# Gate matrix with float32 one-hots, a 5 to 3 split of the weighting and one eviction per group; gate loads of two groups and a row ring of four in the expert loop

## The diff under test

hot2 becomes float32 with the same layout and form as hot1. GpSimd weights five tokens of each group and ScalarE three. The two evictions of a group become one of 1,024 elements, written with the tokens innermost. TensorE waits once per group for the eviction of two groups earlier, and signals once. ScalarE's part of the stage is unrolled and no longer in a hardware loop. In the expert loop one gate load of twice the bytes serves two groups, and the row ring has four tiles for five.

```diff
-RING = 5
+RING = 4
...
-        key1, key2, gate = sb("gm_key1", [P, DT]), sb("gm_key2", [P, DT], BF16), sb("gm_gate", [P, DT])
+        key1, key2, gate = (sb(f"gm_{x}", [P, DT]) for x in ("key1", "key2", "gate"))
         turned_in = (key1, key2, gate)
-        iota2 = sb("gm_iota", [P, NK, G8], BF16)
         hot1, wgt = sb("gm_hot1", [P, 2, G8, NK]), sb("gm_wgt", [P, 2, G8, NK])
-        hot2 = sb("gm_hot2", [P, 2, NK, G8], BF16)
+        hot2 = sb("gm_hot2", [P, 2, G8, NK])
...
-                dve.tensor_copy(iota2[:], iota.unsqueeze(2).broadcast_to([P, NK, G8]))
...
+        BYPOOL = 5
+        NG8 = DT // G8
         with nc.Block() as block:
...
+            def one_hots(dve, g, q, first):
+                cols = bass.ds(G8 * g, G8)
+                if not first:
+                    dve.wait_ge(weighted, g - 1)
+                    dve.wait_ge(last_weighted, g - 1)
+                dve.tensor_tensor(hot2[:, q], iota.unsqueeze(1).broadcast_to([P, G8, NK]),
+                                  key2[:, cols].unsqueeze(2).broadcast_to([P, G8, NK]),
+                                  ALU.is_equal).then_inc(hot2_made, 1)
+                if not first:
+                    dve.wait_ge(used, g - 1)
+                dve.tensor_tensor(hot1[:, q], iota.unsqueeze(1).broadcast_to([P, G8, NK]),
+                                  key1[:, cols].unsqueeze(2).broadcast_to([P, G8, NK]),
+                                  ALU.is_equal).then_inc(hot1_made, 1)
+
+            def weigh_most(pool, g, q, first):
+                cols = bass.ds(G8 * g, BYPOOL)
+                pool.wait_ge(hot2_made, g + 1)
+                if not first:
+                    pool.wait_ge(used, g - 1)
+                pool.tensor_tensor(wgt[:, q, 0:BYPOOL], hot2[:, q, 0:BYPOOL],
+                                   gate[:, cols].unsqueeze(2).broadcast_to([P, BYPOOL, NK]),
+                                   ALU.mult).then_inc(weighted, 1)
+
+            def multiply(pe, g, q, first):
+                pe.wait_ge(hot1_made, g + 1)
+                pe.wait_ge(weighted, g + 1)
+                pe.wait_ge(last_weighted, g + 1)
+                if not first:
+                    pe.wait_ge(copied, g - 1)
+                for i in range(G8):
+                    mm = pe.matmul(m.ps[:, 2 * q + i // 4, (i % 4) * P:(i % 4) * P + P], hot1[:, q, i, :],
+                                   wgt[:, q, i, :], start=True, stop=True)
+                mm.then_inc(used, 1)
 
...
-                def group(g, first, q):
-                    cols = bass.ds(G8 * g, G8)
-                    if not first:
-                        dve.wait_ge(weighted, g - 1)
-                        dve.wait_ge(last_weighted, g - 1)
-
-                    dve.tensor_tensor(hot2[:, q], iota2[:], key2[:, cols].unsqueeze(1).broadcast_to([P, NK, G8]),
-                                      ALU.is_equal).then_inc(hot2_made, 1)
-                    if not first:
-                        dve.wait_ge(used, 2 * (g - 1))
-                    dve.tensor_tensor(hot1[:, q], iota.unsqueeze(1).broadcast_to([P, G8, NK]),
-                                      key1[:, cols].unsqueeze(2).broadcast_to([P, G8, NK]),
-                                      ALU.is_equal).then_inc(hot1_made, 1)
-
...
+                for g in range(2):
+                    one_hots(dve, g, g % 2, True)
+                with dve.Fori(1, NG8 // 2) as i:
+                    for q in range(2):
+                        one_hots(dve, 2 * i + q, q, False)
...
-                def group(g, first, q):
-                    cols = bass.ds(G8 * g, G8 - 2)
-                    pool.wait_ge(hot2_made, g + 1)
-                    if not first:
-                        pool.wait_ge(used, 2 * (g - 1))
-                    pool.tensor_tensor(wgt[:, q, 0:G8 - 2], hot2[:, q, :, 0:G8 - 2].rearrange("p n t -> p t n"),
-                                       gate[:, cols].unsqueeze(2).broadcast_to([P, G8 - 2, NK]),
-                                       ALU.mult).then_inc(weighted, 1)
...
-                    for b in range(2):
-                        if not first:
-                            pe.wait_ge(copied, 2 * (g - 2) + b + 1)
-                        for i in range(4):
-                            mm = pe.matmul(m.ps[:, 2 * q + b, i * P:i * P + P], hot1[:, q, 4 * b + i, :],
-                                           wgt[:, q, 4 * b + i, :], start=True, stop=True)
-                        mm.then_inc(used, 1)
...
-                def weigh(g, q):
-
+                def weigh_rest(g):
                     act.wait_ge(hot2_made, g + 1)
-                    for i in (G8 - 2, G8 - 1):
-                        ins = act.activation(wgt[:, q, i], hot2[:, q, :, i], ACT.Copy,
-                                             scale=gate[:, bass.ds(G8 * g + i, 1)])
+                    for i in range(BYPOOL, G8):
+                        ins = act.activation(wgt[:, g % 2, i], hot2[:, g % 2, i], ACT.Copy,
+                                             scale=gate[:, G8 * g + i:G8 * g + i + 1])
                     ins.then_inc(last_weighted, 1)
 
-                def copy_out(blk, i, q):
-
-                    for bank in (2 * q, 2 * q + 1):
-                        u = 4 * i + bank
-                        act.wait_ge(used, u + (2 * blk * GROUPS + 1))
-                        act.copy(out[:, blk % 2, :, bass.ds(4 * u, 4)].rearrange("p n t -> p t n"),
-                                 m.ps[:, bank, :].rearrange("p (t n) -> p t n", t=4)).then_inc(copied, 1)
-
...
+                    act.wait_ge(used, g + 1)
+                    act.copy(out[:, blk % 2, :, G8 * i:G8 * i + G8],
+                             m.ps[:, 2 * (g % 2):2 * (g % 2) + 2, :].rearrange("p b (t n) -> p n (b t)", n=NK)).then_inc(copied, 1)
+
+                weigh_rest(0)
+                for g in range(NG8):
+                    if g + 1 < NG8:
+                        weigh_rest(g + 1)
+                    copy_out(g)
 
...
-        gates = sb("x_g", [P, NBLK, GR, TBG])
+        gates = sb("x_g", [P, NBLK, 2 * GR, TBG])
...
-                                  ap=[[NK * TBG, P], [NK * NK * TBG, NBLK], [1, GR * TBG]])
+                                  ap=[[NK * TBG, P], [NK * NK * TBG, NBLK], [1, 2 * GR * TBG]])
...
-                    if not first:
+                    if p == 0 and not first:
                         sp.wait_ge(gated, GR * g)
                         load_gates(g)
...
-                    if i == 0:
-                        dve.wait_ge(g_loaded, 16 * (g + 1))
+                    if i == 0 and g % 2 == 0:
+                        dve.wait_ge(g_loaded, 16 * (g // 2 + 1))
                     dve.wait_ge(gelu_done, 2 * (g * GR + i) + 2)
                     x = act[:, i].rearrange("p (b t) -> p b t", t=TBG)
-                    dve.tensor_tensor(x, x, gates[:, :, i], ALU.mult).then_inc(gated, 1)
+                    dve.tensor_tensor(x, x, gates[:, :, GR * (g % 2) + i], ALU.mult).then_inc(gated, 1)
```

More of the change, by code:

```diff
@@ L1848, in _ @@
-                all_groups(dve, group)
+                for g in range(2):
[3 more added lines that the diff above has]
+                        one_hots(dve, 2 * i + q, q, False)
             @block.gpsimd
             def _(pool):
-                def group(g, first, q):
-                    cols = bass.ds(G8 * g, G8 - 2)
-                    pool.wait_ge(hot2_made, g + 1)
-                    if not first:
-                        pool.wait_ge(used, 2 * (g - 1))
-                    pool.tensor_tensor(wgt[:, q, 0:G8 - 2], hot2[:, q, :, 0:G8 - 2].rearrange("p n t -> p t n"),
-                                       gate[:, cols].unsqueeze(2).broadcast_to([P, G8 - 2, NK]),
-                                       ALU.mult).then_inc(weighted, 1)
@@ L1861, in _ @@
-                all_groups(pool, group)
+                for g in range(2):
+                    weigh_most(pool, g, g % 2, True)
+                with pool.Fori(1, NG8 // 2) as i:
+                    for q in range(2):
+                        weigh_most(pool, 2 * i + q, q, False)
             @block.tensor
             def _(pe):
[L1865 to L1868, removed]
-                    for b in range(2):
-                        if not first:
-                            pe.wait_ge(copied, 2 * (g - 2) + b + 1)
-                        for i in range(4):
-                            mm = pe.matmul(m.ps[:, 2 * q + b, i * P:i * P + P], hot1[:, q, 4 * b + i, :],
-                                           wgt[:, q, 4 * b + i, :], start=True, stop=True)
-                        mm.then_inc(used, 1)
@@ L1877, in _ @@
-                all_groups(pe, group)
+                for g in range(2):
+                    multiply(pe, g, g % 2, True)
+                with pe.Fori(1, NG8 // 2) as i:
+                    for q in range(2):
+                        multiply(pe, 2 * i + q, q, False)
             @block.scalar
             def _(act):
-                def weigh(g, q):
+                def weigh_rest(g):
```

(25 more changed lines are left out.)

## The computation

```python
eidx = jnp.take_along_axis(cidx, sel, axis=-1)        # i1 * P_NKEYS + i2
gate = jax.nn.softmax(sc, axis=-1)
hid = jnp.einsum('thkd,td->thk', u_tab[eidx], xb, preferred_element_type=jnp.float32)
act = (jax.nn.gelu(hid, approximate=False) * gate).astype(xb.dtype)
return jnp.einsum('thk,thkd->td', act, v_tab[eidx])
```

## The kernel as it stood

| what | value |
|---|---|
| time, median of 3 | 4511.67 us |
| profiled execution, its own time | 4513.42 us |
| its span | 4511.3 us |
| mean granted TensorE clock | 0.935 |
| PE busy | 3938.8 us (87%) |
| DVE busy | 2812.1 us (62%) |
| ACT busy | 1202.3 us (27%) |
| GpSimd (POOL) busy | 1159.1 us (26%) |
| gate stage: GpSimd, gm_wgt from gm_hot and gm_gate, x100 | 257.2 us busy, 2572 ns each |
| gate stage: DVE, gm_hot in bfloat16 (L1840), x100 | 230.1 us busy, 2301 ns each |
| gate stage: DVE, gm_hot in float32 (L1844), x100 | 121.1 us busy, 1211 ns each |
| gate stage: ACT, gm_wgt of one token (L1885), x200 | 95.6 us busy, 526 ns each |
| gate stage: ACT, gm_out from PSUM (L1894), x192 | 184.7 us busy, 1059 ns each |
| gate stage: PE matmuls (L1873), x1600 | 206.8 us busy |
| gate loads of the expert loop, x52 | 800 KB each |

### Profiler output for the unedited kernel

The page is one execution under the profiler, slowest core; times in us unless marked ns, Lnnn a source line. Parts: engine busy times, 40 slices in busy tenths (PEclk is TensorE's granted clock), DMA queues, the critical chain, the costliest instruction groups (busy, mean ns, idle before and its releaser), DMA issues. The chain is left out here.

```text
span 4511.3 us, 58138 instructions
## 1 busy us (share of the span) xinstructions
PE 3938.8 (87%) x21975; PEld 3716.8 (82%) x21975; DVE 2812.1 (62%) x5005; ACT 1202.3 (27%) x1883; POOL 1159.1 (26%) x704
## 2 busy tenths in 40 slices
PE   4999755659999789996666989999999999999998
PEld 2897544538888689995556989999999999999998
DVE  3001324352222358889996868888788688888884
ACT  2112324221111222235884112222222222222221
POOL 0001000000000022224774223334333244444440
PEclk8999767569999899999998999999999999999999
DMA  2110210011112022212335557777777587878872
GB/s 98 43 43 27 80 25 19 11 36 44 43 43 76 15 65 69 69 64 86 165 152 178 153 181 236 229 231 237 241 225 235 164 257 248 248 241 255 255 242 72
DMA packets 538695, 608.92 MB, mean 135 GB/s; under 512 B 223713, under 2 KB 446865, under 8 KB 534435
## 3 DMA queue, kind: packets, MB, share of 16 engines
q1 hardware_dynamic: 460875, 328.01, 24.7%
q0 software_dynamic: 73728, 268.47, 17.7%
q10 hardware_dynamic: 3936, 10.44, 0.6%
HBM read 535.79 MB, written 71.57 MB: 135 GB/s over the span
## 5 line engine op out<-in xcount | busy, mean ns | idle before, releaser
L2280 DVE TENSOR_TENSOR xn<-xn,ps 128x400 f32<-128x400 f32 x816 | 459.0, 569 | 275.7 <-PE ps L84 275.5
L82 PE MATMUL ps<-x_act_high,x_v_high 128*128 128x400 f32 x1664 | 574.7, 345 | 14.5 <-DVE xn L2280 10.6
L82 PE MATMUL ps<-hn_high,x_u_high 128*128 128x400 f32 x1664 | 574.1, 345 | 9.0 <-DVE x_u_low L2211 9.0
L83 PE MATMUL ps<-x_act_low,x_v_high 128*128 128x400 f32 x1664 | 573.9, 345 | 0.0
L84 PE MATMUL ps<-x_act_high,x_v_low 128*128 128x400 f32 x1664 | 573.3, 345 | 0.0
L83 PE MATMUL ps<-hn_low,x_u_high 128*128 128x400 f32 x1664 | 571.5, 343 | 0.0
L84 PE MATMUL ps<-hn_high,x_u_low 128*128 128x400 f32 x1664 | 570.3, 343 | 0.0
L2203 POOL DMA_INDIRECT row_ring<-in_u_rows,row_index x256 | 347.4, 1357 | 572.3 <-DVE row_hid L2237 509.6
L2203 POOL DMA_INDIRECT row_ring<-in_v,row_index x256 | 353.1, 1379 | 509.1 <-DVE row_out L2246 471.8
L82 PEld LDWEIGHTS ps<-x_act_high,x_v_high 128*128 128x128 f32 x1664 | 314.2, 189 | 15.2 <-DVE xn L2280 11.0
L1873 PE MATMUL ps<-gm_wgt,gm_hot 128*128 128x128 f32 x1600 | 206.8, 283 | 135.6 <-ACT gm_out L1894 129.8
(11 more groups left out here) (360 smaller groups left out, 8025.1 us busy)
## 6 DMA issues: line engine op xcount, KB each, us to landing
xn<-in_u SPq DMA_DIRECT2D x128, 512.0 KB, 4.3
xn<-in_v SPq DMA_DIRECT2D x128, 512.0 KB, 6.0
gates<-gm_out SPq DMA_DIRECT2D x25, 2048.0 KB, 6.3
x_g<-gates SPq DMA_DIRECT2D x52, 800.0 KB, 7.3
wg_raw<-in_w_m SPq DMA_DIRECT2D x24, 512.0 KB, 3.7
kept<-kept_act ACTq DMA_DIRECT2D x24, 400.0 KB, 2.4
k_g<-gates SPq DMA_DIRECT2D x12, 800.0 KB, 8.4
k_act<-kept SPq DMA_DIRECT2D x24, 400.0 KB, 3.2
```

The lines of the kernel that those rows point to most:

```text
L82: pe.matmul(out, w[0], x[0], start=first, stop=False)
L83: pe.matmul(out, w[0], x[1], start=False, stop=False)
L2280: dve.tensor_tensor(m.xd[:, j, a:z], m.xd[:, j, a:z], m.ps[:, 4 + x % 4, 0:DCH], ALU.add).then_inc(added, 1)
```

## Measured

The kernel needs nearly the same time, 0.28% less.

The changed kernel took 4498.52 us (median of 15 runs, 4493.14 to 4504.06), against 4511.33 us (15 runs) of the kernel before: a ratio of 0.9972 with an interval of 0.9964 to 0.9980. It became 12.8 us faster, where 30 us slower was forecast; the time lies in the stated range of 4,490 to 4,565 us, but on the other side of the kernel before.

A forecast was written before the change was run, and what follows sets the result against it. The prediction took the DVE's and GpSimd's turns to bound the gate stage: +0.58 us for hot2 and -0.28 for GpSimd make the period about 3.67 us, 30 us more over 100 groups, thus 4,541 us, between 4,490 and 4,565.

The forecast's parts named there:

- the start of the expert loop: Expert loop: PE is busy all of the 1,550 us, so fewer and longer gate loads can give nothing there.
- The mechanism of the gate stage: Gate stage: DVE and GpSimd take turns on operations with two SBUF operands; period is a sum, 0.55, 1.13 and 1.69 us.
- The DVE's term: Gate stage: hot2 in float32, of hot1's form, takes 1.13 instead of 0.55 us per group (+0.58).
- GpSimd's term: Gate stage: GpSimd weights 640 elements for 768, so 1.69 x 5/6 = 1.41 us per group (-0.28).
- What was absorbed: Expert loop: ring of four rows and gate load of 1.6 MB might add a few us of waiting, expected to be absorbed.
- The rival that was named: Gate stage: hot1 doesn't hold GpSimd up, float32 reads take about 1.6 us, period 3.0, kernel 4,475 us; chance of faster 0.19.

## Looking back

### Why the prediction was wrong

The forecast was 4,541 us, slower by 30; measured were 4498.52, faster by 12.8. Two steps make up the difference of 42.5 us: the gate stage, forecast 30 us slower and measured 4.3 faster (about 34 us, 30 of them the size of GpSimd's turn), and the start of the expert loop (about 8 us), which was set to nothing.

**The mechanism of the gate stage was right.** The prediction read the DVE and GpSimd as taking turns on operations with two SBUF inputs, and the period of a group of eight tokens as the sum of hot2 and hot1, the DVE's two one-hots, and of the part of GpSimd's weighting beyond the end of hot1. For hot2 and GpSimd that is shown: with GpSimd's tokens cut from five to three, and no edit to the DVE, the DVE's hot2 instruction fell from 2.27 to 1.84 us, the period from 3.32 to 2.89 us and the kernel from 4498.52 to 4456.71 us; the first hot2 of the stage, with GpSimd still idle, took 1.22 us. In four kernels (before, changed, three tokens, and the kernel before with the 5 to 3 split alone) hot2 ends a fixed time after GpSimd, 0.54 to 0.55 us in bfloat16 and 1.08 in float32. The Trainium skill, in SBUF — State Buffer, "Who interferes with whom", states that a DVE instruction with two SBUF inputs contends with a GpSimd instruction that reads SBUF, and calls the contention an exclusive lock. This case's traces agree, with those numbers.

**The DVE's term was right to 0.05 us.** For the float32 hot2 it forecast 1.13 us for 0.55; measured 1.08, which is 5 us of the 34.

**GpSimd's term was mis-sized, and that turned the sign of the stage.** It was scaled by elements alone, from 1.69 to 1.41 us. Measured 1.11. The kernel before with nothing but the 5 to 3 split, the one-hot left in bfloat16, gives 1.43 us, so the scaling by count held within one layout, and what it missed is that in the changed kernel GpSimd reads packed float32 where it read bfloat16 elements 16 bytes apart. That is worth 0.32 us per group. The sum per group is then

| | hot2 | hot1 | GpSimd beyond hot1 | sum, us |
|---|---|---|---|---|
| before | 0.55 | 1.13 | 1.69 | 3.37 |
| split 5 to 3 alone | 0.54 | 1.14 | 1.43 | 3.11 |
| the change | 1.08 | 1.14 | 1.11 | 3.33 |
| forecast for the change | 1.13 | 1.13 | 1.41 | 3.67 |

In words: the split saves 0.26 us, the float32 one-hot costs the DVE 0.54 us and saves GpSimd 0.32. The net is -0.04 us times 100 groups, which agrees with the 4.3 us that the kernel with the stage's change alone gained (4507.02 for 4511.33 us). The trace of before could have warned. GpSimd's float32 multiplication of 800 elements took 1.93 us, and this one of 256, a subtraction of an earlier stage, 0.90:

```profile
1571.54 0.90 POOL L259 TENSOR_TENSOR hng_low<-n_full,hng_high 128x256 fp32r<-128x256 f32 x1
```

Thus 1.9 ns per element, or 1.46 us for 768, where 1.69 were seen. The Trainium skill's GPSIMD Engine Reference, section 7, states that a kernel on GpSimd pays about half as much again per element when it reads SBUF with a step over 8 bytes. The direction agrees with this case and the size is smaller: 1.43 against 1.11 us for 640 elements (29% more), or 2.0 ns per element in the one layout (1.69 less 1.43 over 128) and 1.7 in the other (1.11 less 0.68 over 256), a fifth more. Type and step changed together here, so no run separates them.

**The main cause of the measured gain was in the expert loop, which the prediction set to nothing.** It argued from the window of 2,850 to 4,400 us, where TensorE is busy all the time, that the loop change can give nothing. In that window it gave nothing. But the loop begins 200 us earlier, with its first loads issued close together and the DMA share mostly at 1.03 to 1.05, and there the DVE waited 9.4 us for the second group's gates and TensorE 10.6 us behind it. The loop change alone took 4502.78 us, 8.5 less than before, with TensorE's wait down to 3.1 us (2.8 in the changed kernel). The ring of four alone took 4503.30 us, 8.0 less than before, and left a wait of 3.6 us; the doubled gate load alone took 4500.65 us, 9.2 less than the 4509.85 of before measured beside it, and left 0.8. Each removes most of the wait, and together they remove it once. Of the 12.8 us, 8.5 come from here and 4.3 from the gate stage. Why a smaller ring lets the gate load land earlier (9.4 us for 16.5) stays open: fewer rows in flight beside it is the reading of the timelines, and no run isolates it.

**What was absorbed was absorbed.** The prediction expected a few us of row waits in the DVE from the smaller ring, without effect on TensorE. They rose from 0.2 to 10.9 us (7.6 and 3.3 for the two tables), and the kernel is faster. ScalarE was forecast at 3.4 us per group and needs 2.0, and is not the limit at either value.

**The rival that was named** (hot1 doesn't hold GpSimd up, period 3.0 us, 4,475 us) was right in that the bfloat16 reads are dear, and the kernel did become faster, but not on its path: GpSimd's instruction took 2.07 us and not 1.6, and the period is 3.33 us. That hot1 holds GpSimd up is read from the rows, since no run took hot1 away. The 640 float32 elements took 2.07 us beside hot1, more than the 1.93 us of a float32 multiplication of 800 with no DVE instruction on two SBUF inputs beside them. And the part beyond the end of hot1 is nearly proportional to the elements, 1.11 us for 640 and 0.68 for 384, as if all of them came after it.

### What to carry to other kernels

Where two engines take turns, the period is the sum of their turns, and a change of operand type moves both terms: price each from a row with the same type and the same step, since counting elements carries over only within one layout. Test the parts of a change one by one: here the new split in the old layout (4482.06 us, 27.8 less than before) beats the whole change (4498.52 us, 12.8 less), because the float32 one-hot costs the DVE more than it gives GpSimd. And read the start of a loop apart from its steady state: a window with TensorE at 100% says nothing of the first two rounds, where the first loads are issued close together; here one more tile of prefetch went with 16.5 us for 9.4 until the gates that were needed next had landed.

### What the runs showed of the hardware that was not expected

A ring with one tile less made the kernel 8.0 us faster (4503.30 for 4511.33 us), though the DVE waited longer for rows: the gate load beside it landed in 9.4 us where it had taken 16.5.

ScalarE's eviction of 1,024 elements with eight tokens innermost takes 1.01 us, where two of 512 elements each, four tokens at a time written 128 bytes apart, take 1.91. Its activation of 128 elements takes 0.39 us on packed float32 and 0.53 us on bfloat16 elements 16 bytes apart.
